# Projections ahead of attention, output and gate-and-up weights multiplied unsplit, and a longer first lap of weight loads

## What was changed

TensorE multiplies all xbc and z units before `attend(0)`; heads 0 to 2's scores and the compressed branch are still between them. The state-space matmuls follow attends 0 to 6, the transposes of the mixer output attend 10, and output rows 0 to 5 attends 12 to 15. The output matrix is reordered so that the state-space half of its rows comes first. xbc 1 gets a PSUM bank of its own (4), output rows go to banks 6 and 7.

The 8 output units and the first 12 gate-and-up units (`WHOLE_CHUNKS = 3`) join `DIRECT`: no rounding, no rest. Their operands are `mixed` and `y_whole` in float32; `yhi` and `ylo` are made from `y_whole` afterwards, for chunks 3 to 10. From chunk 3 on, `whi` is used as before. Until then its six places are raw slots: the first lap becomes 36 loads, the second group of six (`U_GU0 + 3` to `+ 8`) into the places of `whi`. These six places are not in `C_RING`. The one spare place and one of the three hidden-tile places are dropped.

```diff
-HID_SLOTS, HID_TILES = 3, 12
-FIRST_LAP = C_RING[:-K_SLOTS] + [ALL_SLOTS] + C_RING[-K_SLOTS:] + [ALL_SLOTS + 1 + i for i in range(HID_SLOTS)]
+HID_SLOTS, HID_TILES = 2, 8
+FIRST_LAP = (C_RING[:R_SLOTS] + [ALL_SLOTS + i for i in range(W_SLOTS)] + C_RING[R_SLOTS:]
+             + [ALL_SLOTS + W_SLOTS + i for i in range(HID_SLOTS)])
+WHOLE_CHUNKS = 3
+U_SPLIT = U_GU0 + 4 * WHOLE_CHUNKS
-DIRECT = [*range(U_W1, U_XBC), *range(U_U, U_END)]
+DIRECT = [*range(U_W1, U_XBC), *range(U_OUT0, U_SPLIT), *range(U_U, U_END)]
-ON_POOL = [*range(U_XBC, U_OUT0 + 4), U_OUT0 + 5]
+ON_POOL = range(U_XBC, U_OUT0)
...
# SyncE: what the first loads into each region wait for
+                elif u == first_x:
+                    sp.wait_ge(ssm_mm, SSM_CB)
+                elif u == first_x + X_SLOTS:
                     sp.wait_ge(qk_done, HEADS)
+                elif u == first_f:
+                    sp.wait_ge(ssm_mm, SSM_STATE)
+                    sp.wait_ge(xdt_done, 2)
+                elif u == second_keys:
                     sp.wait_ge(qk_done, 2 * HEADS)
+                elif u == second_keys + K_SLOTS:
                     sp.wait_ge(biased, 2 * HEADS)
                     sp.wait_ge(pv_done, HEADS - 1)
...
# ScalarE: the first six roundings of gate and up wait until the raw units in whi are used
+                if k >= U_SPLIT and SPLIT[PLACE[k] - W_SLOTS] < U_OUT0:
+                    act.wait_ge(unit_used, U_OUT0 + R_SLOTS + W_SLOTS)
...
# VectorE: the order up to the heads
             conv(0)
             ...
             add_bias(0)
             add_bias(1)
+            conv(1)
             silu(0)
             ...
+            conv(2)
+            silu(1)
+            compressed_bias()
+            add_bias(2)
+            conv(3)
+            silu(2)
+            compressed_scale()
             scale(0)
+            for j in range(4, 8):
+                conv(j)
+                silu(j - 1)
+            silu(7)
...
# TensorE
+            def whole_product(k, o, y, c, first, last_k):
+
+                return T.matmul(o, y, raw_tiles[raw_slot(k)][:, c], start=first, stop=last_k)
...
             xbc(0)
+            xbc(1)
             ...
             scores(0)
             scores(1)
+            xbc(2)
             ...
+            scores(2)
+            xbc(3)
             ...
+            xbc(4)
+            xbc(5)
+            pe.wait_ge(cscaled, 1)
             ...
+            xbc(6)
+            xbc(7)
+            pe.wait_ge(conv_done, 6)
+            for r in range(4):
+                wide_unit(U_Z + r, range(2 * r, 2 * r + 2), 512, ps[:, B_Z, :], OWN).then_inc(unit_used, 1)
...
+            attend(12)
+            out_row(0)
+            attend(13)
+            out_row(1)
+            attend(14)
+            out_row(2)
+            attend(15)
+            out_row(3)
+            out_row(4)
+            out_row(5)
             values(HEADS - 1)
...
             for n in GU0:
-                chunk(n, full_products, y_full, input_gate(0, n == GU0[0]))
+                if n < WHOLE_CHUNKS:
+                    chunk(n, whole_product, y_unsplit, input_gate(0, n == GU0[0]))
+                else:
+                    if n == WHOLE_CHUNKS:
+                        pe.wait_ge(ylo_done, 1)
+                    chunk(n, full_products, y_full, input_gate(0, False))
```

More of the change, by code:

```diff
@@ L576, in _ @@
             hi(27)
+            tanh(2)
             act.wait_ge(cbiased, 1)
@@ L1182, in boundary @@
                 V_.tensor_scalar(root_diag[:], ident[:], r, None, ALU.mult).then_inc(diag_done, 1)
+                if m == 0:
+                    for n in range(2, 4):
+                        dve.wait_ge(h_tr, n + 1)
+                        for kt in (2 * n, 2 * n + 1):
+                            V_.tensor_scalar(y_whole[:, kt, :], ps[:, B_NEXT[0][n], kt % 2 * P:kt % 2 * P + P],
+                                             next_gain[:, 0, kt:kt + 1], None, ALU.mult).then_inc(y_dve, 1)
+                    V_.scalar_tensor_tensor(h[:], rows_gained[:], r, h[:], ALU.mult, ALU.add).then_inc(h_done, 1)
+                    dve.wait_ge(hsq_done, 1)
+                    add_eps(stat[:, 2, 3:4], RMS_EPS)
+                    dve.wait_ge(yhi_done, 1)
+                    V_.tensor_tensor(ylo[:], y_whole[:], yhi[:].bitcast(f32), ALU.subtract).then_inc(ylo_done, 1)
+                    return
                 lo(k_next + W_SLOTS - 3)
@@ L1542, in _ @@
             scores(1)
-            xbc(1)
+            xbc(2)
             pe.wait_ge(cmp_silu, 1)
@@ L1564, in _ @@
                                     start=(part == 0), stop=(part == 1))
-            last.then_inc(cqk_done, 1)
+            last.then_inc(cmp_mm, 1)
+            xbc(4)
+            xbc(5)
+            pe.wait_ge(cscaled, 1)
+            for hd in range(HEADS):
+                last = T.transpose(ps[0:N_CMP, B_CTR + hd // 4, (hd % 4) * P:(hd % 4) * P + P], pc[:, hd, :], ident[:])
+            last.then_inc(cmp_mm, 1)
+            xbc(6)
[3 more added lines that the diff above has]
+                wide_unit(U_Z + r, range(2 * r, 2 * r + 2), 512, ps[:, B_Z, :], OWN).then_inc(unit_used, 1)
             def segments():
@@ L1596, in bn_transpose, with out_row, mixed_tile @@
                 last.then_inc(bn_tr, 1)
-            scores(2)
-            attend(0)
-            xbc(3)
-            pe.wait_ge(cscaled, 1)
-            for hd in range(HEADS):
-                last = T.transpose(ps[0:N_CMP, B_CTR + hd // 4, (hd % 4) * P:(hd % 4) * P + P], pc[:, hd, :], ident[:])
-            last.then_inc(cp_tr, 1)
-            xbc(4)
-            attend(1)
-            for j in range(5, 8):
-                xbc(j)
-                attend(j - 3)
-            pe.wait_ge(conv_done, 6)
-            for r in range(4):
-                wide_unit(U_Z + r, range(2 * r, 2 * r + 2), 512, ps[:, B_Z, :], OWN).then_inc(unit_used, 1)
-            attend(5)
-            segments()
-            attend(6)
+            def out_row(r):
+                if r < 4:
+                    pe.wait_ge(mixs_out, r + 1)
+                else:
+                    pe.wait_ge(mixa_out, r - 3)
+                row(U_OUT0, KT, r, whole_product, mixed_tile(r))
+            def mixed_tile(r):
+                return mixed[:, (r + 4) % KT, :]
+            attend(0)
+            segments()
+            attend(1)
             pe.wait_ge(xbc_ready, 6)
             xn_transpose(0)
-            attend(7)
+            attend(2)
             xn_transpose(1)
             xn_transpose(2)
-            attend(8)
+            attend(3)
             xn_transpose(3)
@@ L1653, in _ @@
                                 start=True, stop=True)
-            last.then_inc(y_diag, 1)
-            attend(12)
-            attend(13)
-            pe.wait_ge(biased, 2 * HEADS)
-            pe.wait_ge(mixa_lo, 1)
-            row(U_OUT0, KT, 0, full_products, y_full(0))
-            attend(14)
-            pe.wait_ge(mixa_lo, 2)
-            row(U_OUT0, KT, 1, full_products, y_full(1))
-            attend(15)
-            pe.wait_ge(mixa_lo, 3)
-            row(U_OUT0, KT, 2, full_products, y_full(2))
+            last.then_inc(ssm_mm, 1)
+            for j in range(7, 11):
+                attend(j)
             pe.wait_ge(y_normed, 2)
```

289 lines of the change are left out of this document (137 added, 152 removed).

## What the kernel has to compute

```python
for layer in range(DEPTH):
    y = rms_norm(h, gains[0])
    y = attn_ssm_mixer(y, ...) if layer % 2 == 0 else chunked_gmlp(y, ...)
    h = h + rms_norm(y, gains[1])
    y = swiglu_ffn(rms_norm(h, gains[2]), ...)
    h = h + rms_norm(y, gains[3])
```

## Baseline

| what | value |
|---|---|
| time, median of 3 runs | 441.49 us (440.02 to 442.57) |
| the profiled execution | 440.65 us; span of its slowest core 438.9 us (cores 435.1 to 438.9) |
| TensorE busy | 392.8 us, 89% of the span |
| VectorE, ScalarE, GpSimd busy | 255.6, 205.4, 63.6 us |
| DMA | 121.75 MB, mean 277 GB/s over the span |
| last group on TensorE (`hid_own`, 88 records) | 9.8 us idle before them, 9.6 us of it until a load landed |
| costliest groups | VectorE `low` 96 times, 112.9 us; ScalarE `whi` 113 times, 113.2 us |

### Its profile

How to read it: one execution, slowest core, us unless ns; L and a number is a source line. 1 busy time by engine, 2 the same in 40 slices (tenths; PEclk the granted TensorE clock), 3 DMA queues, 4 the chain that set the end, 5 groups by cost and what they waited for, 6 DMA issues and landing times.

```text
span 438.9 us, 5558 instructions; the slowest of 8 cores (435.1 to 438.9 us)
## 1 busy us (share of the span) xinstructions
PE 392.8 (89%) x2042; PEld 264.4 (60%) x2042; DVE 255.6 (58%) x412; ACT 205.4 (47%) x339; POOL 63.6 (14%) x61
## 2 busy tenths in 40 slices
PE   2899997999999899999999999999999997766764
PEld 2699765788887668788888788775334321111110
DVE  1865998769977959999999797794001200000001
ACT  2863376325469549887777787871012110001000
POOL 0005049324205830200000000200000000000000
PEclk9999998999999999999999999999999999998998
DMA  6939399312359999999999999999999999999991
GB/s 194 337 132 322 121 255 325 136 49 96 101 207 320 325 314 283 339 342 291 314 336 346 329 313 309 356 321 311 310 348 345 329 312 342 346 317 298 345 336 43
DMA packets 35053, 121.75 MB, mean 277 GB/s; under 512 B 4305, under 2 KB 5457, under 8 KB 34897
## 3 DMA queue, kind: packets, MB, share of 16 engines
q1 hardware_dynamic: 35026, 121.40, 84.9%
HBM read 121.12 MB, written 0.26 MB: 277 GB/s over the span
## 4 chain that ended last, share of the span: by engine, by line
PE 53%; issue 23%; DVE 17%; DMA 3%; ACT 2%; SPq 0%; POOLq 0%; POOL 0%; DVEq 0%; ACTq 0%
PE ps L1500 9%; PE ps L1501 9%; PE ps L1502 9%; PE ps L1493 7%; DVE low L877 2%; DMA xT<-in_x_cols 2%; DVE conv_acc L1024 2%; PE ps L1348 2%; PE ps L1350 1%; PE ps L1349 1%; DVE prob L1043 1%; PE ps L1464 1%; DMA raw<-in_stream 1%; PE ps L1366 1%; PE ps L1367 1%
## 5 line engine op out<-in xcount | busy, mean ns | idle before, releaser
L877 DVE TENSOR_TENSOR low<-raw,whi 128x1024 fp32r<-128x1024 f32 x96 | 112.9, 1231 | 16.5 <-ACT whi L459 16.2
L459 ACT ACTIVATE whi<-raw 128x1024 fp32r<-128x1024 f32 x113 | 113.2, 1058 | 17.5 <-DMA raw<-in_stream 7.5
L1493 PE MATMUL ps<-raw,y_own 128*64 128x512 f32 x240 | 58.3, 605 | 11.9 <-DMA raw<-in_stream 10.8
L1500 PE MATMUL ps<-whi,yhi 128*128 128x512 f32 x136 | 55.0, 404 | 1.6 <-DVE ylo L1057 0.7
L1502 PE MATMUL ps<-whi,ylo 128*128 128x512 f32 x136 | 53.3, 392 | 0.0
L1501 PE MATMUL ps<-low,yhi 128*128 128x512 f32 x136 | 53.2, 391 | 0.0
L782 POOL TENSOR_TENSOR low<-raw,whi 128x1024 fp32r<-128x1024 f32 x17 | 41.0, 2427 | 43.1 <-ACT whi L459 43.1
L1493 PEld LDWEIGHTS ps<-raw,y_own 128*64 128x64 f32 x240 | 14.8, 136 | 48.6 <-DMA raw<-in_stream 26.9
L773 POOL TENSOR_TENSOR rst<-stat,half 128x1 f32<-128x1 f32 x9 | 6.8, 782 | 244.3 <-DVE stat L1207 121.0
L1493 PE MATMUL ps<-raw,hid_own 128*64 128x512 f32 x88 | 25.0, 647 | 9.8 <-DMA raw<-in_stream 9.6
L1500 PEld LDWEIGHTS ps<-whi,yhi 128*128 128x128 f32 x136 | 25.6, 188 | 9.1 <-issue 2.0
(11 more groups left out here) (283 smaller groups left out, 664.0 us busy)
## 6 DMA issues: line engine op xcount, KB each, us to landing
raw<-in_stream SPq DMA_DIRECT2D x219, 512.0 KB, 17.9
xT<-in_x_cols SPq DMA_DIRECT2D x4, 512.0 KB, 11.2
lnw_bc<-in_ln_w SPq DMA_DIRECT2D x1, 1024.0 KB, 15.2
rows_gained<-in_gains SPq DMA_DIRECT2D x2, 512.0 KB, 16.3
h<-in_x SPq DMA_DIRECT2D x1, 512.0 KB, 10.2
ws<-in_w_s SPq DMA_DIRECT2D x1, 512.0 KB, 12.7
rows_gained<-in_gains SPq DMA_DIRECT2D x4, 128.0 KB, 16.4
pad<-in_key_pad SPq DMA_DIRECT2D x1, 256.0 KB, 16.5
```

What stands on the lines that cost most here:

```text
L459: nc.scalar.activation(whi[:, PLACE[k] % W_SLOTS, :], raw_tiles[raw_slot(k)][:], ACT.Copy).then_inc(hi_done, 1)
L877: V_.tensor_tensor(low_tiles[raw_slot(k)][:], raw_tiles[raw_slot(k)][:], whi[:, s, :].bitcast(f32), ALU.subtract).then_inc(lo_done, 1)
L1493: last = T.matmul(ps[HALF * hf:HALF * hf + HALF, bank, :], operands[hf], raw_tiles[raw_slot(k)][:, 512 * hf:512 * hf + 512], start=first, ...
L1500: T.matmul(o, y[0], w_hi, start=first, stop=False)
```

## Measured

The kernel now needs 0.95% less time.

The changed kernel takes **437.18 us** (median of 7 runs, 436.27 to 438.88) where the kernel before takes 441.49 (440.02 to 442.57, 7 runs here): a ratio of 0.9905 with a 95% interval of 0.9882 to 0.9928, 4.3 us faster. The prediction was 433.4, range 429.5 to 438.5: the sign and the range hold, but little more than half of the 8.1 us is there. The profiled execution took 437.79 us, the span of its slowest core is 436.1 (of the kernel before: 440.65 and 438.9).

A forecast was written before the change was run, and what follows sets the result against it. TensorE sets the pace, the load stream the end: unit 39's landing plus 236.3 plus 1.75 us. Landing at 194.95 instead of 202.6 takes 7.65 off: 433.0 profiled, 433.8 from the median; given 433.4, range 429.5 to 438.5.

The forecast's parts named there:

- z's end: Last z matmul of the projections: taken at 117.6 us, 10.2 earlier than before, with bounds 116 and 121.
- VectorE's sum of 19.05 us: VectorE from 92.7 to 111.8: compressed branch 4.7, bias and scale 1.4, three convolutions 11.55, two gates 1.4.
- TensorE alone at 110.1: When TensorE would reach z's first matmul without VectorE; with VectorE at 111.8 it waits 1.7 us.
- TensorE's own sum of 50.1: Projections, first xbc to last z matmul: 61.8 less 7.1 moved work, 2.5 and 0.4 waits, 1.7 clock loss.
- The 2 MB of other loads: Other weights and a gain, counted with 40 units as 44 unit times of 1.63 us, from about 114 to 186.
- an empty stretch of 5 to 9 us: Load stream near 186 to 195, ended by use of gate-and-up unit 9; its absence would show the prediction wrong.
- 14 us gained, about 7 given back: Load stream: of some 14 us gained, about 7 are lost while unit 39's load waits for unit 9.
- Does the 7.65 last?: Whether unit 39 landing 7.65 us earlier reaches the end: yes; 10.55 of 12.2 room at the load at 286.0, ceiling 9.3.
- the rival of the thin queue: Behind the hole, two loads under way, 1.8 us a unit instead of 1.63: 28 units lose 4.8, giving 438; 10 %.
- More gain: VectorE's waits from 127.8 to 175.2 vanish, TensorE reaches unit 9 three us earlier: 430; 12 %.
- No change: Attention without projections is bound by VectorE and ScalarE round trips, TensorE 7.5 us later: 440.5; 10 %.
- Slower: Projections follow VectorE from 92.7 to 111.8; six steps each waiting 1.7 us for ScalarE give 443.2; 6 %.

The follow-up runs named there:

- run 1: Changed kernel without the six early loads into the places of the rounded copies, a first lap of 30 loads: 436.77 us, ratio 0.9913 to the kernel before.
- run 4: Changed kernel with 20 added transposes of the identity (some 2.3 us) between the boundary and the first chunk: 439.73 us, ratio 0.9979 to the kernel before.
- run 5: Changed kernel with ScalarE's rounding of the third z unit moved behind the tanh of xbc 4: 435.68 us, ratio 0.9843 to the kernel before.
- run 6: Run 5's kernel with the scale of head 0 also moved behind the convolution of xbc 5: 436.37 us, ratio 0.9856 to the kernel before.
- run 3: Changed kernel with every unsplit product of layer 0 made for half its columns, 0.86 us a unit: 433.28 us, ratio 0.9827 to the kernel before.
- run 2: Changed kernel with the gain for the down rows loaded ahead of gate-and-up unit 39: 435.88 us, ratio 0.9898 to the kernel before.
- run 11: Changed kernel with the gains and the layer norm's weights written out for 128 partitions: 435.87 us, ratio 0.9855 to the kernel before.
- run 9: Changed kernel with the edits of run 5 and run 2 together: 433.32 us, ratio 0.9799 to the kernel before.
- run 12: Changed kernel with 7 transposes of the identity (0.8 us) added ahead of xbc 7: 439.31 us, ratio 0.9923 to the kernel before.

## Afterwards

### Why the prediction was right and wrong

Counted from the first xbc matmul, forecast (first xbc matmul at 66.0) against the mean over the cores:

| step | forecast | measured |
|---|---|---|
| z ends | 51.6 | 54.3 |
| output rows end | 104.0 | 105.5 |
| first chunk starts | 108.4 | 109.7 |
| load of unit 39 starts | 125.65 | 127.25 |
| load of unit 39 lands | 128.95 | 130.6 |

**Right: what bounds, and the place.** The load of the 40th gate-and-up unit waits for unit 9, and TensorE's course up to there sets it (runs 1 and 4). It landed within 1.7 us of the forecast, 6.6 ahead of the kernel before where 7.65 was forecast. The load took 3.4 to land (mean), forecast 3.3. Unsplit units took 1.72, forecast 1.71 from bounds of 1.67 and 1.75. The estimate of 1.87 by the Trainium skill's count of four passes (FP8 and Floating Point Precision, "TensorE Precision Notes") lies above the trace. The roundings for chunk 3 held nothing up.

**Mis-sized: z's end.** The step was VectorE's sum of 19.05 us, "to 111.8", and a wait of 1.7 ahead of z. VectorE took 20.0 on core 5 (92.4 to 112.4), so the sum looks nearly right, but by two errors: 2.5 us of it were waits for GpSimd (2.1 at the product of run 5, 0.4 at a gate, 1.10 instead of 0.68), which the list did not have, and its other items were 1.5 too dear. The forecast's other figure, TensorE alone at 110.1, doesn't follow from its sum: 66 + 50.1 less z's 5.6 is 110.5. A wait of 0.77 fell ahead of xbc 7, and on seven of eight cores the clock was at half behind it, which neither the forecast nor a rival had: z's first matmul came 1.4 late, and z took 7.1 where 5.6 was forecast. Without both, run 6 gives z's end at 50.0: TensorE's own sum of 50.1 was right.

The walk on core 5 of the changed kernel: its first instruction, the gate beside an earlier subtraction of GpSimd, and the last three of the convolution of xbc 5:

```profile
92.37 0.42 DVE L1077 TENSOR_TENSOR pc<-ps,dcmp 128x248 f32<-128x248 f32 x1 [0.39 <-PE ps L1588]
...
96.83 2.40 POOL L799 TENSOR_TENSOR low<-raw,whi 128x1024 fp32r<-128x1024 f32 x1 [9.47 <-ACT whi L464]
98.68 1.10 DVE L1048 SCALAR_TENSOR_TENSOR xbcT<-xbcT,conv_acc 128x512 f32<-128x512 f32 x1
...
110.07 2.32 DVE L1039 SCALAR_TENSOR_TENSOR conv_acc<-ps,cols_t,conv_acc 128x511 f32<-128x511 f32 x3
```

**Mis-sized: the stream ahead of the gap.** It was to be empty from 186, 120 us after the first xbc matmul; unit 38 landed after 127.8. The 2 MB of other loads were counted at the rate of units, 6.5 us. Unit 23 to 24 took 11.6, of which one unit is 1.6: they take 10. That is 3.5 of the 7.8; the rest was there before, for the last output unit landed 53.6 after the first xbc matmul, and the forecast's 114 and one unit time are 49.6. So an empty stretch of 5 to 9 us never came, which the prediction itself had named as a sign of being wrong; there was a thin queue (DMA share 0.59 to 0.64). It didn't move the landing of unit 39, which hangs on TensorE, but the "14 us gained, about 7 given back" were 7.9 gained and 1.3 given back at that load.

**Wrong: "Does the 7.65 last? It lasts".** The check asked only whether later loads had room (the one at 286.0). It didn't ask how fast units land while a queue fills again. Units 40 and 41 landed 3.0 and 2.6 us behind the one before them (1.8 and 1.6 in the kernel before): 2.2 us gone in two units. Then the gain for the down rows took 3.3 of the stream instead of 2.8, and down unit 0 was 0.7 worse: 6.6 had become 3.7. This is the rival of the thin queue, given 10 %; its mechanism is what happened, its size (28 units at 0.17) wasn't: the loss fell on the first few loads. That the time lies in the range is in part luck: the forecast's bounds were drawn for an earlier or later unit 9, which came within 1.7 us, and the 2.9 us lost behind it at down unit 0 were put at nothing; the measured 437.18 is nearer to this rival's 438 than to the forecast's 433.4. Run 3 shows the gap's whole price (5.1 at down unit 0), run 2 that a load put into it gets about 3.7 back.

**The other rivals.** "More gain" wanted unit 9 three us earlier; it came 1.6 later. "No change" expected attention 7.5 us later: the rows ended 1.5 later than forecast, less than z was late (2.7). "Slower" named the right place, VectorE's walk to the convolution of xbc 5, and the wrong engine: GpSimd held it, not ScalarE, and z's first matmul came at 47.2 from the first xbc matmul, 1.4 later than forecast, with 6 to go until the gain was gone.

### What to carry to other kernels

Where a load waits for a slot, its landing is set by the use of the slot, but what is worth more is the state of the queue behind it: put loads that wait for nothing (a gain, a norm's weights) into the gap, and don't buy early loads that end in the same gap. Before an order of instructions is trusted, look for small instructions that last as long as something on GpSimd; one such wait of 2.1 us, with the half clock behind it, moved z by 3.6. An engine's sum that comes out right is no proof of its items: compare them one by one with the new trace.

### What the runs showed of the hardware

A VectorE product of 128 x 8 with both inputs in SBUF lasts 2.3 us when it starts 0.12 us behind a GpSimd subtraction of 128 x 1024, and 0.17 otherwise. A load of 512 KB that reads one row of 4 KB for all partitions takes 3.3 us of the stream behind a thin queue, and 1.6 when the rows are written out; one of 1 MB with a row of 8 KB takes 4.4 either way (run 11). Loads of 512 KB land 3.1 to 3.9 us after their start alone; in the changed kernel units 40 and 41 land 3.0 and 2.6 us apart with two to five under way, and in the kernel before the same two land 1.8 and 1.6 apart with eleven or twelve. An idle time of 0.8 us was followed by half the clock for about 7 us on most cores and by no fall on others (five of eight fell in run 2, seven in the changed kernel), and in runs 5 and 9 a wait of 0.8 ahead of z left the clock at 1.00 on every core. Longer waits went both ways too: 1.7 ahead of z was followed by half the clock on all eight cores of run 12 and on none of the three in run 2 that had it; a wait of 1.7 for `dec` in run 5 on none, and one of 2.2 in run 6 on six of eight. What decides that these runs don't show. In run 2 the fall was worth 1.3 to 1.7 us at z's end.
